# The first sixteen k-tiles of six output-projection tiles, multiplied inside the delta layer's last turn

## What was changed

Four parts.

1. **The start.** PE, DVE and SP no longer wait for GpSimd's memsets; ACT waits only at turn 0's first `evac`, which writes into xp. The zeroing of X and XT moves from the block's start to turn 1's `mput` step; turn 1's `xput` waits for it.
2. **Other places.** Both tables have new numbers. In the 16 ordinary turns the k-steps and the steps themselves stay the same; where they stand between the k-steps changes. Turn 15 now also loads and splits the first sub-blocks that the last turn uses.
3. **K-steps in the last turn.** Turn 16 gets 96 k-steps: sub-blocks 0 and 1 (k-tiles 0 to 15) of the output projection's tiles 0 to 5. Before them, `oload` brings o's k-tiles 0 to 15 from DRAM into four slots (two of xp, y and th, free by then), `osplit` splits them into xh and xl, which the projections of layer A no longer need. After a tile's 16 k-tiles, `part` adds the residual on DVE, and ACT's queue writes the sum over the residual's tile in DRAM; `pres` fetches the residual. The throwaway matmuls go.
4. **The projection.** It takes the 16 held k-tiles from xh and xl, loads only o's k-tiles 16 to 31, begins with tiles 6 to 15 (all four sub-blocks) and ends with tiles 0 to 5 (sub-blocks 2 and 3 only, on top of the stored sum). The attention reuses xh and xl where it had buffers of its own. The last projection has the same instructions as before.

```diff
 class Turn:
     def has(self, kind):
+        if kind in ("kstep", "load", "split"):
+            return self.front or self.early
         return self.front if kind in self.order.ahead else self.behind
...
 PAIR_PLACES = {
-        "kkq": [8.01, 10.01, 13.01],
+        "kkq": [9.01, 9.02, 13.02],
...
-            body(Turn(order, PAIRS - 1, split=False))
-            body(Turn(last_order, PAIRS, front=False, before=order))
+            body(Turn(order, PAIRS - 1))
+            body(Turn(last_order, PAIRS, front=False, before=order, early=True))
+        o_slots = [xp[:, 0, 0:NTOK], xp[:, 1, 0:NTOK], y[:, 0:NTOK], th[:, 0:NTOK]]
...
+                    elif what == "oload":
+                        if k == 0:
+                            wait(sp, kept.after(turn, 3, ago=1))
+                            wait(sp, silu.after(turn, 3, ago=1))
+                            wait(sp, z_made.after(turn, 5, ago=1))
+                            sp.wait_ge(o_out.sem, 16 * min(EARLY_K // 2, PAIRS - 1))
+                        if k >= O_SLOTS:
+                            wait(sp, o_lo.after(turn, k, back=O_SLOTS))
+                        sp.dma_start(o_slots[k % O_SLOTS], scratch["o"][k]).then_inc(o_in[k % O_SLOTS], 16)
+                    elif what == "pres":
+                        wait(sp, part_made.after(turn, m, back=2) if m >= 2 else kq_made.after(turn))
+                        sp.dma_start(res[:, m % 2, 0:NTOK], scratch["h0"][m]).then_inc(res_in[m % 2], 16)
                     elif what == "mput":
+                        if turn.fixed and turn.p == 1:
+                            sp.wait_ge(ready, 1)
+                            for name in ("X", "XT"):
+                                sp.dma_start(all_units(scratch[name]), TT[:]).then_inc(zeroed, 16)
...
-            sp.wait_ge(ready, 1)
-            for name in ("X", "XT"):
-                sp.dma_start(all_units(scratch[name]), TT[:]).then_inc(zeroed, 16)
-            sp.wait_ge(zeroed, 32)
...
-                    if not turn.front and what in ("kkq", "inv1", "inv2", "seq1", "seq2", "seq3", "otr"):
-                        keep_busy(BUSY_A)
...
                             if n % 2 == 0 and not (turn.fixed and p == 0 and t < 2):
-                                wait(pe, z_made.after(turn, 4 + t, ago=1) if t < 2 else xp_made.after(turn, t - 2))
+                                wait(pe, z_made.after(turn, 4 + t, ago=1) if t < 2 else (part_made if turn.early else xp_made).after(turn, t - 2))
+                        if turn.early and n < 2:
+                            wait(pe, o_lo.after(turn, KSUB * n + k))
...
         @block.scalar
...
+                    elif what == "osplit":
+                        if k == 0:
+                            act.wait_ge(sub_used, SUBS * PAIRS)
+                        act.wait_ge(o_in[k % O_SLOTS], 16 * (k // O_SLOTS + 1))
+                        nc.scalar.activation(xh[:, k], o_slots[k % O_SLOTS], ACT.Copy).then_inc(o_hi.sem, 1)
+                    elif what == "part":
+                        wait(act, part_made.after(turn, m))
+                        act.dma_start(scratch["h0"][m], partial[:, m % 2, 0:NTOK]).then_inc(part_out[m % 2], 16)
...
         @block.vector
...
+                    elif what == "osplit":
+                        wait(dve, o_hi.after(turn, k))
+                        nc.vector.tensor_tensor(xl[:, k], o_slots[k % O_SLOTS], xh[:, k].bitcast(F32), ALU.subtract
+                                                ).then_inc(o_lo.sem, 1)
+                    elif what == "part":
+                        dve.wait_ge(res_in[m % 2], 16 * (m // 2 + 1))
+                        dve.wait_ge(sub_used, SUBS * PAIRS + 2 * m + 2)
...
+                        for e in range(2):
+                            s = slice(e * HALF, (e + 1) * HALF)
+                            v = nc.vector.tensor_tensor(partial[:, m % 2, s], res[:, m % 2, s], main[2 * (m % 2) + e][:, 0:HALF], ALU.add)
+                        v.then_inc(part_made.sem, 1)
...
-def project_back(nc, top, io, keep, tag, kt, o_dram, w, residual, out=None):
+def project_back(nc, top, io, keep, tag, plan, o_dram, w, residual, held=0, out=None):
...
+        def operand(k):
+            return (keep["xh"][:, k], keep["xl"][:, k]) if k < held else (oh[:, k - held], ol[:, k - held])
...
+            plan = [(m, range(0, VH // KSUB)) for m in range(EARLY, KT)] + [(m, range(EARLY_K // KSUB, VH // KSUB)) for m in range(EARLY)]
+            project_back(nc, sems, io, keep, "a_", plan, scratch["o"], w_out[0], scratch["h0"], held=EARLY_K)
```

More of the change, by code:

```diff
@@ L124, in runs @@
         def runs(s):
+            if self.early and s[0] in ("load", "split"):
+                return (RAW_RING if s[0] == "load" else SPLIT_RING) <= s[1] < self.order.subs
             if s[0] == "load" and s[1] < RAW_RING:
@@ new lines @@
+        "split": [7.02, 10.01, 13.03, 21.02, 24.03, 29.01, 42.01, 51.01, 58.01, 69.01, 75.01, 85.01, 94.01, 96.04],
+        "kkq": [9.01, 9.02, 13.02],
+        "evac": [15.02, 32.01, 53.02, 61.02],
+        "mput": [24.01],
+        "mget": [30.02],
+        "fsub": [25.01, 26.01, 27.01],
+        "xput": [68.04],
+        "xget": [72.01],
+        "inv1": [53.03, 54.02, 56.02, 59.03],
+        "inv2": [55.01, 57.01, 59.01, 68.05],
+        "spread": [59.02, 74.03],
+        "knat": [38.01, 49.01, 49.02],
@@ L307 @@
-        "put": [84.01],
+        "tab": [0.04],
+        "decay": [0.06],
+        "load": [20.01, 21.01, 22.01, 71.03, 72.03, 74.03, 78.02, 82.02, 83.01, 86.02, 89.01, 90.02, 91.02, 94.01,
+            96.01],
+        "split": [3.03, 7.04, 14.02, 22.02, 22.03, 36.01, 43.02, 48.01, 61.01, 69.02, 72.02, 85.01, 92.02, 93.02],
+        "kkq": [0.07, 0.09, 1.04],
+        "evac": [0.05, 1.02, 4.01, 94.03],
+        "mput": [26.01],
+        "mget": [46.03],
+        "fsub": [7.03, 12.01, 21.02],
+        "xput": [73.03],
@@ new lines @@
+        "xget": [75.02],
+        "inv1": [41.01, 42.01, 44.01, 57.02],
+        "inv2": [43.01, 45.01, 47.03, 63.02],
+        "spread": [47.02, 66.02],
+        "knat": [4.02, 23.01, 29.01],
+        "vnat": [2.03, 6.03, 12.04],
+        "tap": [7.02, 31.01, 46.01, 51.01, 60.01, 67.03, 69.01, 73.02, 90.04, 91.03, 92.01, 93.01, 96.02, 96.03,
+            96.04, 96.05],
+        "conv": [1.06, 2.01, 5.01, 38.01],
+        "silu": [0.02, 11.02, 15.01, 74.02],
+        "square": [75.01, 77.01],
+        "sumsq": [6.04, 56.02],
@@ L1303, in project_back @@
     used = slice(cols[0].start, NTOK)
+    subs = [(m, j) for m, js in plan for j in js]
+    kt = KSUB * (1 + max(j for _, j in subs))
+    first = [sum(len(js) for _, js in plan[:i]) for i in range(len(plan) + 1)]
     with ExitStack() as ctx:
@@ L1397, in finish @@
[L1397 to L1404 removed]
+                        nc.tensor.transpose(E[0][:, P * c:P * c + P], h[:, i % 2, N_META + P * c:N_META + P * c + P], ident[:, :])
@@ L1491, in body @@
+            for i, (m, js) in enumerate(plan):
+                if i == 0:
+                    for n, _ in enumerate(js):
+                        for g in ahead(n):
+                            split(g)
+                        for k in o_tiles(n):
+                            at = k - held
+                            dve.wait_ge(o_hi, at + 1)
+                            nc.vector.tensor_tensor(ol[:, at, used], o_raw[:, at % o_ring, used], oh[:, at, used].bitcast(F32), ALU.subtract
                                                     ).then_inc(o_lo, 1)
-                    for g in range(per, per + 2):
-                        split(g, g)
-                else:
-                    for g, at in parts(m, second):
-                        split(g, at)
@@ L1497, in body @@
-                dve.wait_ge(sub_used, per * m + per)
-                if known and m < 2:
-                    dve.wait_ge(res_in[o], 16)
-                else:
-                    dve.wait_ge(res_in[o], (m - o + 2) * 8)
+                    for g in range(len(js) + bool(held), len(js) + split_ring):
+                        split(g)
+                else:
+                    for n, _ in enumerate(js):
+                        split(first[i] + n + split_ring)
+                dve.wait_ge(sub_used, first[i + 1])
```

361 lines of the change are left out of this document (169 added, 192 removed), and 12 rows, old and new, of tables (LAST_PAIR_PLACES, PAIR_PLACES).

## The computation

```python
o = rms_norm(o, out_norm_g) * silu(z)              # per value head, 128 wide
return h + o.reshape(B, L, 32 * 128) @ w_out, ...  # 4096 x 2048
```

## The kernel as it stood

| | us |
|---|---|
| median of 3 runs | 3876.9 (3874.71 to 3882.92) |
| the profiled execution | 3877.53 |
| its span | 3875.1 |
| turns 0 to 15 of the delta layer, from PE's first matmul to the last k-step | 116.1 to 1912.8 |
| the last turn, to the projection's first matmul | 1912.8 to 2041.0 |
| the projection `a_` | 2041.0 to 2474 |

### One profiled run, no edit

One profiled execution on the slowest core, in us unless ns is written; L12 is line 12 of the kernel. 1 busy time (PEld: TensorE's weight loads), 2 busy tenths in 40 slices (PEclk: granted clock), 3 DMA queues, 4 the chain that ended last, 5 costly groups with the idle time before them and its releaser, 6 DMA issues. The chain is left out here.

```text
span 3875.1 us, 65853 instructions
## 1 busy us (share of the span) xinstructions
PE 3645.0 (94%) x26701; PEld 3440.9 (89%) x26701; DVE 2370.9 (61%) x4544; ACT 1411.2 (36%) x3003; POOL 6.0 (0%) x10
## 2 busy tenths in 40 slices
PE   5899999999999999999877999789999999999799
PEld 3799999999999899999777999689999999999699
DVE  4477887777888777788733222455665656566422
ACT  4234444444444443444313111223333333333322
POOL 0000000000000000000000000000000000000000
PEclk8899999999999999999978999989999999999899
DMA  3333333334432334333216333233333233332343
GB/s 108 108 86 95 96 88 85 87 80 100 100 88 80 82 85 100 95 93 86 51 25 192 107 104 108 81 107 91 104 88 111 82 105 93 90 105 82 114 133 97
DMA packets 697186, 369.21 MB, mean 95 GB/s; under 512 B 124851, under 2 KB 666918, under 8 KB 696326
## 3 DMA queue, kind: packets, MB, share of 16 engines
q1 hardware_dynamic: 604726, 293.09, 29.2%
q10 hardware_dynamic: 92160, 71.92, 6.1%
HBM read 309.39 MB, written 55.55 MB: 94 GB/s over the span
## 5 line engine op out<-in xcount | busy, mean ns | idle before, releaser
L838 PE MATMUL main<-xh,w_hi 128*128 128x280 f32 x3072 | 715.3, 314 | 22.7 <-DVE w_lo L1076 22.7
L838 PE MATMUL main<-xh,w_lo 128*128 128x280 f32 x3072 | 647.3, 292 | 0.0
L838 PE MATMUL main<-xl,w_hi 128*128 128x280 f32 x3072 | 644.2, 291 | 0.0
L838 PEld LDWEIGHTS main<-xh,w_hi 128*128 128x128 f32 x3072 | 490.1, 190 | 32.5 <-issue 23.6
L838 PEld LDWEIGHTS main<-xh,w_lo 128*128 128x128 f32 x3072 | 488.6, 189 | 0.0
L838 PEld LDWEIGHTS main<-xl,w_hi 128*128 128x128 f32 x3072 | 486.2, 188 | 0.0
L1869 PE MATMUL b_main<-xh_b,b_w_hi 128*128 128x272 f32 (+1 forms) x2048 | 457.7, 305 | 12.4 <-DVE b_w_lo L2076 12.4
L1869 PE MATMUL b_main<-xl_b,b_w_hi 128*128 128x272 f32 (+1 forms) x2048 | 427.9, 290 | 0.0
L1869 PE MATMUL b_main<-xh_b,b_w_lo 128*128 128x272 f32 (+1 forms) x2048 | 426.9, 290 | 0.0
L1869 PEld LDWEIGHTS b_main<-xh_b,b_w_hi 128*128 128x128 f32 x2048 | 322.9, 189 | 26.7 <-issue 12.5
L1869 PEld LDWEIGHTS b_main<-xh_b,b_w_lo 128*128 128x128 f32 x2048 | 324.8, 189 | 0.0
(11 more groups left out here) (280 smaller groups left out, 6245.2 us busy)
## 6 DMA issues: line engine op xcount, KB each, us to landing
w_raw<-in_a_w_in SPq DMA_DIRECT2D x192, 512.0 KB, 4.3
a_w_raw<-in_a_w_out SPq DMA_DIRECT2D x64, 512.0 KB, 4.1
b_w_raw<-in_kv_w SPq DMA_DIRECT2D x64, 512.0 KB, 4.2
b_w_raw<-in_b_w_in SPq DMA_DIRECT2D x64, 512.0 KB, 4.1
y_w_raw<-in_b_w_out SPq DMA_DIRECT2D x32, 512.0 KB, 5.6
M<-MT SPq DMA_DIRECT2D x16, 640.0 KB, 3.7
TT<-XT SPq DMA_DIRECT2D x16, 640.0 KB, 4.9
o<-ot ACTq DMA_DIRECT2D x16, 560.0 KB, 3.9
```

The lines of the kernel that those rows point to most:

```text
L838: m = nc.tensor.matmul(main[2 * (t % 2) + h][:, 0:HALF], hi[:, n % SPLIT_RING, k, :], x[:, KSUB * (n % 2) + k, h * HALF:(h + 1) * HALF], s ...
```

## Forecast, written ahead of the run

PE bounds ordinary turns and the projection; the last turn waits on the inverse's chain. Start -11.9, turns -6, last turn with projection -74.6 sum to -92.5 on 3877.5: 3785.0, median 3784 us, range 3750 to 3818.

## Measured

Faster: a run takes 2.9% less time than it did.

The changed kernel takes 3766.4 us (median of 4 runs, 3760.3 to 3772.5), 0.9711 of the kernel before (95% interval 0.9696 to 0.9727). The kernel before was run once more beside it; the median of its four runs is 3878.2. The forecast was 3784 with a range of 3750 to 3818. The profiled execution took 3772.5 us, its span 3770.7, which is 104.4 less than before.

A forecast was written before the change was run, and what follows sets the result against it.

The forecast's parts named there:

- The start: Block's start: without the waits for memsets and zeroing writes, the first weight load and all behind it come 11.9 us earlier.
- no lock between DVE and GpSimd: Start: the first w_lo on DVE overlapping GpSimd's xp memset was priced at 0, at most 0.5 us under a plain lock.
- The ordinary turns: Turns bound by PE: gain 2.0 us a turn less 1.6 for tight places, net -0.4, -6 in 15 turns.
- the two waits: Ordinary turns: PE's waits for kqk (1.24 us) and for TT (0.72) go, 2.0 a turn.
- the new tight places: Ordinary turns: new waits at seq2/seq3 of chunk 5, the second norm's reciprocal and sumsq, about 0.8, 0.6 and 0.2 us.
- The idle time has two main causes, each once a turn: Ordinary turns: PE's 3.1 us idle put down mainly to kkq waiting 1.24 for kqk and seq 0.72 for TT.
- Rival (a): Ordinary turns: removed waits come out with nothing in their place, -30 us instead of -6, 3761; chance 0.2.
- The last turn: Turn 16 with 96 k-steps: last k-step at T+133.8, projection's first matmul at T+145.7, 17.5 us later than before.
- The cost of half clock: Last turn: PE's lower clock behind gaps, priced as one ramp of 2.5 us, bounds 0 and 11.8.
- Rival (c): Last turn's inverse stage: TensorE stays at half clock and o tiles come slower, +12 to +30 us, 3797 to 3815; chance 0.06.
- The projection: Projection: 416 k-tiles 320.3 us, sums of squares 16.6, waits 4; 340.9 in all instead of 433.0.
- the forecast's own range: Whole kernel: 3763 to 3812 us, from turns -15 to +10, last turn -2 to +10, waits -4 to +10.

The follow-up runs named there:

- the second turn-end kernel: Kernel before with the new table's turn-end places, but the first two osq, first otr and first zevac at their old places: 3859.6 us, 0.9956.
- the filled gaps: Changed kernel with throwaway matmuls in the gaps of the last turn's first 38 us: 3762.8 us, 0.9694.
- the two-tile kernels: Changed kernel with last-turn k-steps for two projection tiles instead of six: 3817.2 us; the same with throwaway matmuls ahead of the last turn's chunk steps: 3804.6 us.
- the second profile of the changed kernel: Changed kernel run once more, unedited, on the chip of two kernels with edits between delta layer and projection: 3766.7 us, 0.9705.

## Afterwards

### Why the prediction held, and where it did not

- **The start** was right in mechanism and size: -12.0 from the block's first memset in the kernel that has nothing else, no lock between DVE and GpSimd, nothing for the zeroing.
- **The ordinary turns** are the term that was mis-sized: -26.4 measured for -6. The gain of the two waits (2.0 a turn) was right, and that the first comes from the new turn's end was shown by the second turn-end kernel (-1.2 a turn). The price of the new tight places was right too, in size: 1.5 us of new waits in four places for the 1.6 allowed, though two of the places were others. The step that failed is "The idle time has two main causes, each once a turn": the gain was counted from PE's two longest waits, and PE's busy time was taken as fixed. Nine more waits a turn, for Rr, stood at the weight loads, too short to be listed for PE and mostly counted as busy; three of them went (0.9 us a turn), and the matmuls behind the two long waits got 0.5 back. Rival (a) had the size (-30) but not the way to it: its condition was that nothing comes in the place of the removed waits, and 1.5 us did. That the range held the result owes something to the width that rival (a) gave it.
- **The last turn** was right step by step, within 4 us at each point. The first `inv1` came 3.8 later than forecast, the last k-step 2.5 earlier. The cost of half clock, taken at 2.5 between 0 and 11.8, was 0.5 to 2.5 by the filled gaps. Rival (c) did not occur in the changed kernel, and the two-tile kernels show what it was about: it comes when too few k-steps stand in the stretch.
- **The projection** was right: from its first matmul to its last k-step it took 343.1 us (2018.24 to 2361.36) for the 340.9 forecast, with a wait of 4.3 where the forecast put 4.
- **The rest** was taken as unchanged; it varies by 12.5 us between the profiled executions of these kernels, with the granted clock. Against the sum of 3785.0 the profiled execution is 12.5 lower: +1.0 for the start, -20.4 for the turns, -3.1 for the last turn, +2.1 for the projection, +8.4 for the rest, and some -0.5 outside these stretches. The median lies 6.1 lower still.
- **A slip in the sum**: the upper end of the forecast's own range, from its terms, is 3784 + 10 + 10 + 10 = 3814 and not 3812. Nothing hangs on it.

### What to carry to other kernels

A stage that waits on a chain takes in work of the next stage almost for its full value (10.3 of 12.7 us a tile), as long as that work's operands are ready; price it by the queue of the engine that prepares the operands. When a table of places is changed as a whole, count PE's whole turn from a view, with the waits of its weight loads, not the two largest waits alone, and look which function tables an activation engine's steps share before moving one of them.

### What was not expected of the hardware

The granted clock dips with PE busy throughout: 0.95 over 100 us in the attention of one execution, 1.00 in the same place of another, and nothing in the instructions differs there. It was 0.95 at that place again in the second profile of the changed kernel (2460.9 to 2560.9) and with the start alone (2568.5 to 2668.5). In the 14 profiles of this case the clock falls 23 times with PE busy throughout in the attention (from 100 to 1150 us behind the projection's last sum of squares). Each time it falls within 1 us behind the end of a group of small matmuls, most of them 32x32, of 2.1 us. Here is such a group in the changed kernel, and what follows it at the lower level:

```profile
2798.16 2.14 PE L1990 MATMUL b_E<-const_all,b_pr 32*128 32x32 f32 x18
2800.22 0.77 PE L1934 MATMUL b_main<-xh,b_w_hi 128*128 128x272 f32 x2
2800.79 0.66 PE L1934 MATMUL b_main<-xl,b_w_hi 128*128 128x272 f32 x2
```

At full clock such a pair takes 0.41. There are 15 such groups in that stretch of each profile, 210 in all, and behind most of them the clock stays; what decides is not shown.

And the chunks of the delta rule alone leave the clock at 0.50 for 60 us although PE is busy in 39.3 of them; with six throwaway matmuls before each step it is 0.99.
